# More gathered rows beside each block of the two table passes, and choices of experts at earlier blocks

### What does this kernel compute?

```python
q = (xt @ w_q).reshape(T, PEER_HEADS, 2, PEER_DQ // 2)
s1 = einsum('thc,nc->thn', q[:, :, 0], sub_k1); s2 = einsum('thc,nc->thn', q[:, :, 1], sub_k2)
v1, i1 = top_k(s1, 16); v2, i2 = top_k(s2, 16)
...                       # the best 16 of the 256 sums of each of 8 heads: idx, and g = softmax
act = gelu(einsum('cd,ced->ce', xb, u_tab[ib]))      # 128 rows of u for each token
ffn = einsum('ce,ced->cd', gb * act, v_tab[ib])      # 128 rows of v for each token
x = layer_norm(ALPHA * x + ffn, ln2_g, ln2_b)
```

### What does the change do?

Two constants set how many rows stand beside a block in the first and in the second pass. `CHOICE_SPAN` gives the blocks between which each chunk is chosen, and `EXP_BLOCK` the block after which ScalarE computes the exponents of its gates. No operation is added or removed; what changes is the order of VectorE's, GpSimd's and ScalarE's work.

```diff
-ROWS_U_BLOCK = 2.9
-ROWS_V_BLOCK = 2.1
+ROWS_U_BLOCK = 3.3
+ROWS_V_BLOCK = 2.2
 GATES_LATER = 2
-CHOICE_SPAN = {5: (0, 20), 6: (24, 47), 7: (52, 75), 3: (82, 103), 4: (112, 148)}
+CHOICE_SPAN = {5: (0, 20), 6: (23, 45), 7: (49, 71), 3: (74, 95), 4: (104, 138)}
...
-EXP_BLOCK = {5: 19, 6: 46, 7: 74, 3: 102}
+EXP_BLOCK = {5: 19, 6: 44, 7: 70, 3: 94}
```

### What did one profiled run look like?

How to read it: one execution, slowest core, us unless ns; L and a number is a source line. 1 busy time by engine, 2 the same in 40 slices (tenths; PEclk the granted TensorE clock), 3 DMA queues, 4 the chain that set the end, 5 groups by cost and what they waited for, 6 DMA issues and landing times.

```text
span 3555.2 us, 40390 instructions
## 1 busy us (share of the span) xinstructions
PE 3118.1 (88%) x14161; PEld 1724.8 (49%) x14161; DVE 2569.1 (72%) x5029; ACT 884.5 (25%) x2173; POOL 1611.7 (45%) x1321
## 2 busy tenths in 40 slices
PE   7488879997899996884999998999999999998970
PEld 5467635674566664442444443444434444333430
DVE  5755529987767876886888986768858864556689
ACT  6354211113233331200111562736601000000000
POOL 5500000114666544444444444344336677777563
PEclk9788989998999998897999999999999999999985
DMA  8478632446889979977689999899999999999996
GB/s 276 132 260 329 263 118 90 136 149 215 302 294 319 318 250 336 371 288 299 244 325 351 332 316 372 310 375 348 339 399 366 407 370 356 342 342 368 408 410 250
DMA packets 313258, 1073.17 MB, mean 302 GB/s; under 512 B 36704, under 2 KB 62944, under 8 KB 309216
## 3 DMA queue, kind: packets, MB, share of 16 engines
q0 software_dynamic: 170704, 606.75, 46.8%
q1 hardware_dynamic: 101904, 363.16, 27.6%
q10 hardware_dynamic: 40448, 100.68, 7.7%
HBM read 931.52 MB, written 138.94 MB: 301 GB/s over the span
## 4 chain that ended last, share of the span: by engine, by line
DMA 16%; POOL 13%; PE 12%; DVE 8%; issue 5%; DVEq 1%; ACT 0%; ACTq 0%
DMA rows<-v,expert_ids 9%; PE ps L1807 7%; POOL rows L134 5%; POOL hidden_sums L1772 4%; DMA rows<-u,expert_ids 4%; POOL turned_rows L134 3%; DMA turned_rows<-v,expert_ids 3%; DVE row_sums L169 2%; DMA turned_rows<-u,expert_ids 1%; DVE rows L163 1%; PE ps L108 1%; PE ps L110 1%; PE ps L109 1%; PE ps L1825 1%; PE ps L1826 0%
## 5 line engine op out<-in xcount | busy, mean ns | idle before, releaser
L134 POOL DMA_INDIRECT rows<-u,expert_ids x477 | 588.8, 1234 | 780.4 <-DVE hidden_sums L163 641.7
L1807 PE MATMUL ps<-turned_rows,mixer_state 128*128 128x512 f32 x2048 | 894.8, 595 | 9.3 <-DMA mixer_state<-u_t 8.6
L134 POOL DMA_INDIRECT rows<-v,expert_ids x527 | 603.4, 1145 | 572.4 <-DVE row_sums L169 436.6
L169 DVE SCALAR_TENSOR_TENSOR row_sums<-rows,hidden_sums,row_sums 128x1024 f32<-128x1024 f32 x518 | 657.1, 1281 | 271.1 <-DMA rows<-v,expert_ids 266.2
L1844 PE MATMUL ps<-shared_64k 128*128 128x512 f32 x1536 | 670.2, 599 | 25.2 <-DVE shared_64k L1975 24.3
L1807 PEld LDWEIGHTS ps<-turned_rows,mixer_state 128*128 128x128 f32 x2048 | 385.4, 191 | 479.1 <-issue 463.9
L1844 PEld LDWEIGHTS ps<-shared_64k 128*128 128x128 f32 x1536 | 294.4, 192 | 401.0 <-issue 401.0
L163 DVE CUSTOM_DVE_ANT_0 rows<-rows,x_first 128x1024 f32<-128x1024 f32 x256 | 307.1, 1219 | 63.1 <-DMA rows<-u,expert_ids 60.4
L163 DVE CUSTOM_DVE_ANT_0 rows<-rows,branches 128x1024 f32<-128x1024 f32 x221 | 268.3, 1217 | 80.2 <-DMA rows<-u,expert_ids 77.9
L108 PE MATMUL ps<-x_hi_t_b,shared_64k 128*128 128x384 f16 x912 | 303.3, 333 | 18.3 <-DMA shared_64k<-w_pairs_kept 17.5
L109 PE MATMUL ps<-x_lo_t_b,shared_64k 128*128 128x384 f16 x912 | 303.0, 332 | 0.0
(11 more groups left out here) (529 smaller groups left out, 4968.9 us busy)
## 6 DMA issues: line engine op xcount, KB each, us to landing
mixer_state<-u_t ACTq DMA_DIRECT2D x128, 512.0 KB, 7.2
shared_64k<-v SPq DMA_DIRECT2D x128, 512.0 KB, 7.0
rows<-strips SPq DMA_DIRECT2D x32, 768.0 KB, 7.2
h_kept<-branches ACTq DMA_DIRECT2D x32, 768.0 KB, 10.6
shared_64k<-weights_kept SPq DMA_DIRECT2D x32, 768.0 KB, 9.4
shared_64k<-h_kept SPq DMA_DIRECT2D x32, 768.0 KB, 13.2
shared_64k<-s_pairs_kept SPq DMA_DIRECT2D x32, 512.0 KB, 7.2
rows<-w_t SPq DMA_DIRECT2D x30, 512.0 KB, 5.5
```

Source lines behind the costliest of these rows:

```text
L134: nc.gpsimd.indirect_dma_start(row_tile(M, n), None, A["u" if r < NSEL else "v"], bass.IndirectOffsetOnAxis(ap=M["idx"][:, c, e:e + 1], ax ...
L169: nc.vector.scalar_tensor_tensor(acc[:, e % 2, :], src, hid[:, c % 2, e:e + 1], acc[:, e % 2, :], ALU.mult, ALU.add).then_inc(used, 1)
L1807: m = pe.matmul(ps[:, 4 + u % 4, 0:UT], uk[u % 4][:, k, :], x1t[:, k, :], start=k == 0, stop=k == KD - 1)
```

### How long did it take before?

| | |
|---|---|
| median of three runs | 3563.76 us |
| profiled execution | 3557.03 us, span 3555.2 us |
| TensorE busy | 3118.1 us (88%) |
| VectorE busy | 2569.1 us (72%) |
| GpSimd busy | 1611.7 us (45%) |
| DMA | 1073.17 MB, mean 302 GB/s |
| L1807, first table pass | 1792.2 to 2744.6 us (starts of its first and last matmul) |
| L1844, second table pass | 2746.0 to 3440.0 us |

### Faster or slower?

New time over old: 1.0069, so slower.

The changed kernel took 3582.54 us (median; 3573.55 to 3593.19) against 3563.76 us before: a ratio of 1.0069, 95% interval 1.0054 to 1.0085. It is slower, where faster was forecast.

The account below looks back on a forecast made before the run. It took TensorE and DMA as close limits in both passes, with only the end unshared. Terms -73 + 21 + 11 = -41 us, of which about 30 us kept, gave 3533 us, 8 times in 10 between 3503 and 3566.

Parts of the forecast that it names:

- 73 us off the end: Behind the last matmul: the 57 left-over rows fall to about five, so 73 us leave the end; the norms stay.
- 21 us more in the first pass: First pass: 51 added rows need 69 us of transfers, 48 us are free, so it grows by about 21 us.
- 11 us more in the second: Second pass: 13 added rows take 18 us of transfers at 374 GB/s, 7 us are free: 11 us more.
- 11 us kept back: Whole kernel: of the summed gain of 41 us only about 30 us kept, for window waits and late value places.
- late value places: Value places: the last are now fetched at row 1027 while row 1024 needs them; no separate size given.
- the first pass has room for 51 rows: First pass: VectorE has room, busy 745 of 953 us; transfers have less, 48 us free for 69 us of rows.
- VectorE later at the window starts: Starts of the three windows: ScalarE already waits 44.6 us for VectorE, which now comes 11, 23 and 34 rows later.

### Why was the prediction wrong?

The forecast was 3533 us, 30 us faster: 73 us off the end, against 21 us more in the first pass and 11 us more in the second, and 11 us kept back for VectorE coming later at the windows and for late value places. The kernel became 19 us slower. Two steps failed: the earlier choices of experts stood in the sum at nothing and cost about 25 us, and the rows (gathered table rows that VectorE multiplies and sums) that moved into the passes were priced at 32 us and cost 79 us.

**The end was sized rightly.** Behind the last matmul 114 us became 35 us; the 79 us of left-over rows went, 73 were forecast.

**The main cause of the loss: the choices moved to earlier blocks, which the sum did not count at all.** With the new choices and the old rates the kernel took 3581.87 us, 1.0072 of the kernel before, as much as the whole change (3582.54 us, 1.0069). With the choices beginning early but ending at the old blocks 47, 75 and 103, it took 3558.86 us, 1.0012 of the kernel before. The end of a choice is six groups of long VectorE operations, 2.3 to 2.8 us each, 14.7 us in all. At the old blocks 75 and 103 it ran behind a window, one of the three stretches of 16 blocks in which TensorE also multiplies one-hot tiles that VectorE makes. At the new blocks 71 and 95 it runs inside the second and third window, between the tiles that TensorE is waiting for: with the choices alone VectorE made none for 16 us (2509.95 to 2525.88 us), and TensorE stood 6.6 us. In that run these two places, blocks 70 to 74 and 94 to 100, delay TensorE by 8.7 and 8.1 us of the 24 us by which its first pass grew; in the whole change by 6 and 8.5 us. The sum spoke of rows, norms and transfers and took VectorE's other work as if it had stayed where it was. Another reading, that the scores of chunk 3 are loaded behind a window's 8 MB store and VectorE waits 26.1 us for them, fell: with that load issued first the kernel took 3581.36 us, since VectorE then waited 21 us more for gathered rows.

**The step that the first pass has room for 51 rows (VectorE busy for 745 of 953 us, the transfers with 48 us free) failed, because both figures are means over two kinds of blocks.** In a window a block of TensorE lasts 7.8 us, as weight groups stand between the table's matmuls; outside it lasts 6.9 us. Most of VectorE's idle time was no room either: of the 208 us before, 145 us were waits for gathered rows. Here is the kernel before by stretch, between the first two windows, in the second, between the second and third, and in the third (busy us of each engine, granted clock, DMA share, GB/s):

```profile
2109.00:2212.00 103.00, 100.50 (x263) 44.77 (x261) 67.64 (x158) 19.54 (x54) 45.91 (x39) 1.00 0.97 377
2212.00:2331.00 119.00, 112.08 (x447) 55.92 (x448) 95.97 (x301) 94.38 (x300) 45.21 (x45) 0.96 0.89 306
2331.00:2426.00 95.00, 94.41 (x250) 42.49 (x249) 66.64 (x100) 19.05 (x52) 43.68 (x36) 1.00 1.00 394
2426.00:2542.00 116.00, 114.29 (x460) 56.58 (x459) 102.46 (x287) 94.46 (x300) 47.58 (x48) 1.00 0.90 323
```

Between the windows the DMA engines are full (0.97 and 1.00), and VectorE, busy for 67 us in each of these stretches, waits 34 and 27 us for rows; with them its rows take 103 and 95 us where the 12 blocks beside them take TensorE 85 us. The free transfer time lies in the windows (0.89 and 0.90), and there VectorE waits for TensorE, 17 and 13 us. With 3.3 rows only in the windows (19 rows more, on top of the new choices) the kernel gained 21 us over the choices alone and the waits at the weight groups stayed at 30.4 us for 27.3. With 3.3 only between them (32 rows more) it gained nothing, and the waits rose to 56.9 us. Ahead of the first window VectorE is nearly full: in the first 28 blocks TensorE needs 193 us, and VectorE, from the row beside block 0 to the row beside block 28, needed 178 us before and needs 203 us in the whole change (179 us busy, 20 us waiting for rows), on top of the 22 us that it is behind at the start in both kernels; at the first window TensorE then waits 24 us. In all, 3.3 rows a block lengthened the first pass from 977 to 1015 us over the choices alone, 38 us where 21 were forecast. The warning that the prediction gave, VectorE later at the window starts (12, 23 and 34 rows; the prediction has 11 for the first), was right: ScalarE's wait for it there rose from 44.6 to 87.1 us. Together with its other warning, late value places, it was priced at the 11 us kept back; for the values VectorE then waited 0.7 us.

**The second pass was taken as a matter of transfers (11 us); it is a matter of GpSimd's issues.** Beside each of 128 of its rows GpSimd also gathers a value place (128 single values, which stand for u products of chunk 4). Its timeline in the changed kernel runs without a pause for anybody (start, us, operation, idle before it):

```profile
3103.23 0.94 POOL L134 DMA_INDIRECT rows<-v,expert_ids  x1 [0.31 <-issue]
3104.47 0.95 POOL L1772 DMA_INDIRECT hidden_sums<-h_side_kept,value_places  x1 [0.30 <-issue]
3105.73 1.15 POOL L134 DMA_INDIRECT turned_rows<-v,expert_ids  x1 [0.30 <-issue]
3107.19 1.17 POOL L1772 DMA_INDIRECT hidden_sums<-h_side_kept,value_places  x1 [0.31 <-issue]
3108.66 0.94 POOL L134 DMA_INDIRECT turned_rows<-v,expert_ids  x1 [0.30 <-issue]
```

These 128 rows took 368 us (2896.8 to 3265.0 us), 2.9 us a row, and 373 us in the kernel before, whatever the rate. At 2.2 rows a block they hold the products of 58 blocks, at 2.1 those of 61; TensorE's own time is 5.15 us a block (206 us for 40 blocks near the end), 300 and 314 us. The difference is waited for, unless VectorE comes to this stretch with a lead, and the first pass now leaves it 25 us behind, where it was 7 us before. The wait for products was 22.9 us with the choices alone, 51.5 us with 3.3 rows in the first pass as well, 60.2 us with 2.2 in the second on top. The same limit stood in the kernel before, which met it with its products ready 13 to 24 us ahead of TensorE (0 to 5 us in the changed kernel). That these gathers set it is shown by leaving out every second of the single values of the whole change: the wait fell to 11.0 us, the second pass from 740 to 672 us, the kernel to 3507.89 us, 0.9887 of the kernel before. That run takes away the transfers of 64 gathers as well as their issue. The trace speaks for the issue: in the 368 us GpSimd never paused for more than 0.5 us, while the DMA engines were busy for 0.92 of the time. The Trainium skill ("Perfetto Trace Analysis", DMA Optimizations) says that where the generation of descriptors binds, the engine looks busy with slices rather than the DMA itself. The trace agrees: GpSimd's slices follow each other at 0.30 us, while transfers run at 333 GB/s in this stretch and reach 396 GB/s over the second pass once half of the small gathers are gone.

**The sum that holds.** The choices lengthened the first pass by 24 us and the second by 3 us. The rows lengthened them by another 38 and 41 us, 79 us, which is all that they saved at the end. So on the new choices the rates are worth nothing: 1.0072 of the kernel before without them, 1.0069 with them. The forecast missed more by the price of the rows (79 us for 32) than by the choices, but in this order of steps it is the choices that make the kernel slower than before. Seen from TensorE, the two passes grew by 62 and 44 us, 106 us, and three terms account for it: 50 us more of waits at the weight groups, 36 us more for products, and 23 us more in matmuls at a lower granted clock (busy time 931.7 to 945.2 us and 670.4 to 679.9 us). The steps are in one order only, the rates on top of the choices. The rates without the earlier choice of chunk 3 cannot run, as it would come at row 790, behind its own first row 768. Rates with the choices of chunks 6 and 7 alone put back were not tried, so what the rates would be worth on choices that end behind the windows stays open.

### What carries over to other kernels?

An engine with a fixed program is not free by its mean busy share: ask in which blocks it is free and what it waits for in the others, and put added work where it is free (19 rows in the slow blocks brought 21 us, 32 between them brought nothing). When a schedule is shifted, list the longest operations that move and what they now stand between; the last six groups of two choices, moved among tiles that the next engine waits for, cost the kernel some 20 us. Work left behind the last matmul runs alone at 1.36 us a row; moving it under the passes pays only if the engine that issues it, and the one that consumes it, still have time there.

### What did the runs show of the hardware that was not expected?

- A small gather occupies GpSimd as long as a large one: in the 368 us of the changed kernel issuing a gather of 128 single values took 0.98 us as a median (0.95 to 2.01), one of 128 rows of 4 KB 0.94 us (0.93 to 2.48), each 0.30 us after the last.
- A large store holds up gathers of another queue. The 8 MB store of a window's weights took 26.3 us from issue to landing in the kernel before (median of three). In the run that loads the scores ahead of the store, the store was issued at 2128.26 us and landed at 2159.0 us; the five row gathers issued just behind it took 28 to 30 us to land, and VectorE waited 25.5 us for the first of them, until 2159.4 us. It made no difference to the time whether the 1 MB load of scores was issued ahead of the store or behind it. The Trainium skill ("DMA: Bandwidth & Descriptors", Issuing engines are not separate DMA queues) says that DMAs of all issuing engines run on the same 16 DMA engines and interleave. The trace agrees, but the shares are far from even: from 2134 to 2154 us the store's queue moved 7.62 MB and that of the gathers 0.44 MB.
- TensorE's granted clock fell while it waited. In the 30 us of the changed kernel that hold the wait of 24 us at the first window it is 0.62 of full speed on the mean (parts at 1.2 and parts at 2.4 GHz), in the 15 us that hold the wait of 11.9 us at the start of the second 0.54, and 0.99 in the window between. The first block of table matmuls behind the long wait took 8.3 us, the next 7.1 us:

```profile
1990.00:2020.00 30.00, 5.88 (x20) 2.64 (x18) 28.70 (x94) 5.02 (x17) 19.14 (x15) 0.62 0.71 239
2020.00:2171.00 151.00, 147.59 (x554) 72.22 (x555) 121.81 (x344) 103.13 (x318) 66.71 (x56) 0.99 0.95 353
...
2239.00:2254.00 15.00, 6.29 (x23) 3.49 (x24) 11.90 (x37) 10.90 (x36) 9.24 (x7) 0.54 0.96 360
```
